# Weight loads cut in parts, a fourth slot for long rows, and short rows transposed by TensorE, in a two-branch decoder block

**Trace summary.** How to read it: one execution, slowest core, us unless ns; L and a number is a source line. 1 busy time by engine, 2 the same in 40 slices (tenths; PEclk the granted TensorE clock), 3 DMA queues, 4 the chain that set the end, 5 groups by cost and what they waited for, 6 DMA issues and landing times.

```text
span 2686.4 us, 45316 instructions; the slowest of 8 cores (2651.3 to 2686.4 us)
## 1 busy us (share of the span) xinstructions
PE 2400.5 (89%) x17056; PEld 1302.3 (48%) x17056; DVE 1419.3 (53%) x2948; ACT 1384.6 (52%) x2268; POOL 230.4 (9%) x434
## 2 busy tenths in 40 slices
PE   5888888877998999999978788888789989999998
PEld 3555555554444444444445555555544444444444
DVE  6877777874337432233146777777743373222212
ACT  5777777874227642254237677777732283112111
POOL 0211111110000000000011011111100000000000
PEclk9999899987999999999988999999789999999999
DMA  5597877767217874354246878877761177633322
GB/s 168 96 152 127 144 124 128 138 120 144 46 24 212 196 153 99 110 117 82 76 94 115 130 112 136 136 131 120 123 134 36 27 228 162 116 96 104 73 42 102
DMA packets 546372, 313.83 MB, mean 117 GB/s; under 512 B 504426, under 2 KB 504940, under 8 KB 540268
## 3 DMA queue, kind: packets, MB, share of 16 engines
q1 hardware_dynamic: 522796, 212.88, 38.0%
q0 software_dynamic: 23360, 98.06, 20.4%
HBM read 233.26 MB, written 33.55 MB: 99 GB/s over the span
## 4 chain that ended last, share of the span: by engine, by line
PE 61%; DMA 16%; SPq 8%; ACT 7%; DVE 5%; issue 4%; POOL 0%; DVEq 0%; ACTq 0%; POOLq 0%
PE ps L1230 22%; DMA probt<-prob 12%; PE ps L1245 11%; PE ps L1165 8%; SPq L1818 6%; PE ps L1184 4%; PE ps L1047 3%; ACT prob L1330 3%; PE ps L1022 3%; PE ps L1077 3%; PE ps L1088 3%; DMA xin<-x 2%; SPq L1828 1%; DVE srow L1553 1%; ACT junk L1258 1%
## 5 line engine op out<-in xcount | busy, mean ns | idle before, releaser
L1230 PE MATMUL ps<-reg,wgu 128*128 128x512 bf16 x2816 | 612.0, 379 | 0.0
L1330 ACT ACTIVATE prob<-srow,negmax 128x1536 bf16<-128x1536 f32 (+15 forms) x340 | 477.6, 1415 | 103.3 <-DVE srow L1553 57.8
L1230 PEld LDWEIGHTS ps<-reg,wgu 128*128 128x128 bf16 x2816 | 274.6, 98 | 326.6
L1047 PE MATMUL ps<-vv,probt 128*128 128x129 bf16 (+1 forms) x4352 | 287.4, 216 | 161.0 <-DMA probt<-prob 158.7
L1553 DVE TENSOR_SCALAR_CACHE_REDUCE srow<-ps 128x1024 f32<-128x1024 f32 (+7 forms) x340 | 376.0, 1108 | 88.8 <-PE ps L1022 71.0
L1022 PE MATMUL ps<-qk 80*128 80x512 bf16 (+3 forms) x1280 | 382.3, 373 | 37.5 <-DVE srow L1553 26.2
L1047 PEld LDWEIGHTS ps<-vv,probt 128*128 128x128 bf16 x4352 | 241.3, 103 | 246.9 <-DMA probt<-prob 205.1
L1683 DVE TENSOR_TENSOR actT<-ps,sg 128x512 bf16<-128x512 f32 x176 | 121.7, 691 | 408.3 <-PE ps L1230 392.7
L1245 PE MATMUL ps<-Wd,actT 128*128 128x512 bf16 x1408 | 306.5, 379 | 3.9 <-DVE actT L1683 3.9
L1077 PE MATMUL ps<-reg,wsl 128*128 128x512 bf16 x1024 | 302.1, 399 | 1.7 <-ACT qk L1316 1.5
L1414 ACT ACTIVATE sg<-ps 128x512 f32<-128x512 f32 x176 | 105.2, 598 | 370.6 <-PE ps L1230 370.4
(11 more groups left out here) (113 smaller groups left out, 2639.9 us busy)
## 6 DMA issues: line engine op xcount, KB each, us to landing
wgu<-w_gate_up POOLq DMA_DIRECT2D x44, 1024.0 KB, 9.4
xin<-x SPq DMA_DIRECT2D x51, 512.0 KB, 5.0
x1s<-tst SPq DMA_DIRECT2D x32, 512.0 KB, 3.6
xin<-x1s SPq DMA_DIRECT2D x32, 512.0 KB, 4.1
y<-tst SPq DMA_DIRECT2D x32, 512.0 KB, 2.9
wm<-w_merge POOLq DMA_DIRECT2D x16, 768.0 KB, 7.4
wsl<-w_groups POOLq DMA_DIRECT2D x15, 768.0 KB, 8.0
Wd<-w_down POOLq DMA_DIRECT2D x22, 512.0 KB, 11.8
```

The lines of the kernel that those rows point to most:

```text
L1047: ins = e.matmul(acc[:, c0:c0 + w], lhsT=PT[r.cls][r.pt_slot][:, kt, :], rhs=VV[g % 2][:, kt, v0:v0 + w], start=(a == 0 and kt == 0), stop ...
L1230: ins = e.matmul(ps[:, b0 + up, :], lhsT=wg[:, kc, w0:w0 + 128], rhs=h2T[:, kc, cs], start=(kc == 0), stop=(kc == 7))
L1330: ins = e.activation(out=PROB[r.cls][r.prob_slot][:, 0:r.width], in_=SROW[r.cls][r.s_slot][:, 0:r.width], func=AF.Exp, scale=-1.0, bias=NM ...
```

**Timings so far.**

- median of 3 runs: 2686.71 us (lowest 2679.22)
- profiled execution, its own time: 2687.9 us
- its span, slowest core: 2686.4 us
- TensorE busy: 2400.5 us (89%)
- VectorE, ScalarE busy: 1419.3 us, 1384.6 us
- transposes and other transfers of SyncE's queue: 38.0% of 16 DMA engines' span
- transfers of GpSimd's queue: 20.4%

**Computes.**

```python
proj = rms_norm(x, norm_mix_pre_g) @ w_in
mq, mk, mv, dq, dk, dv, ga, gb = jnp.split(proj, split_at, axis=-1)
ya = moba_attention(heads(mq), heads(mk), heads(mv), moba_slopes)     # softmax over own block and 3 chosen blocks of 256
a = softmax(q1 k1 + bias) - lam * softmax(q2 k2 + bias)               # causal, per block of 128 queries
yb = rms_norm(a @ v, diff_subln_g) * (1.0 - lam_init)
merged = sigmoid(ga) * (ya @ w_branch_a) + sigmoid(gb) * (yb @ w_branch_b)
x = x + rms_norm(merged @ w_out, norm_mix_post_g)
h = rms_norm(x, norm_ffn_pre_g)
x = x + rms_norm((silu(h @ w_gate) * (h @ w_up)) @ w_down, norm_ffn_post_g)
```

**Change tried.** Rows of tiles 0 to 3 are transposed by TensorE too, so 128 of a sequence's 256 rows remain with the DMA. Large rows get a fourth slot for `prob` and for `probt` in groups 0 to 5 (1 to 5 in the first sequence); they are the parts of the other sequence's big buffer that will hold outputs of groups 7 and 6. A row takes the slot that was used longest ago. The weights of a group come in six DMAs and each set of merge weights in three; in the attention stage part p of group g waits until piece 48*(g-2)+2+6*p of the scores has been moved out of PSUM. The waits on them are raised to match. The model's costs and constants change, and so the order of work on all engines.

```diff
-NDMA = 192
+NDMA = 128
...
-        self.by_dma = qt < 4 or qt >= 8
+        self.by_dma = qt >= 8
...
+def spare_slots(first, g, cls):
+
+    return 1 if cls == "large" and (g >= 1 or not first) and g <= 5 else 0
+
+
+def take(last, i, spare):
+
+    usable = last if spare else last[:-1]
+    slot = min(range(len(usable)), key=lambda j: -1 if last[j] is None else last[j])
+    before, last[slot] = last[slot], i
+    return slot, before
...
+    last_prob = {cls: [None] * (PROB_SLOTS[cls] + 1) for cls in PROB_SLOTS}
+    last_pt = {cls: [None] * (PT_SLOTS[cls] + 1) for cls in PT_SLOTS}
...
-                r.s_slot, r.prob_slot, r.pt_slot = (n % S_SLOTS[r.cls], n % PROB_SLOTS[r.cls], n % PT_SLOTS[r.cls])
+                r.s_slot = n % S_SLOTS[r.cls]
                 r.prev_s = before[n - S_SLOTS[r.cls]] if n >= S_SLOTS[r.cls] else None
-                r.prev_prob = before[n - PROB_SLOTS[r.cls]] if n >= PROB_SLOTS[r.cls] else None
-                r.prev_pt = before[n - PT_SLOTS[r.cls]] if n >= PT_SLOTS[r.cls] else None
+                r.prob_slot, r.prev_prob = take(last_prob[r.cls], r.i, spare_slots(first, r.g, r.cls))
+                r.pt_slot, r.prev_pt = take(last_pt[r.cls], r.i, spare_slots(first, r.g, r.cls))
...
+def weights_at(g, part):
+
+    return max(0, PIECES_PER_GROUP * (g - 2) + 2 + 6 * part) if g >= 2 else 0
+
+
+def merge_weights_at(i):
+
+    return PIECES_PER_GROUP * 7 + 3 + 7 * i
...
-    PLACES = {True: (0.022, 0.751, 0.8, 0.7, 0.478, 3.0, 4.692, 2.501, 0.77, 1.474),
-              False: (0.017, 0.79, 0.746, 0.67, 1.179, 1.381, 10.067, 3.603, 1.166, 1.329)}
+    PLACES = {True: (0.021, 0.79, 1.069, 0.581, -0.961, -3.737, 3.163, 2.632, 0.778, 1.325),
+              False: (0.045, 0.815, 0.812, 0.657, 0.106, 4.44, 9.074, 4.448, 1.145, 1.107)}
...
-        q["wl"] = [(0, ("wl", g)) for g in range(1, 8)] + [(0, ("wm", j)) for j in range(2)]
+        q["wl"] = [(weights_at(g, part) / PIECES_PER_GROUP, ("wl", g, part)) for g in range(1, 8) for part in range(6)]
+        q["wl"] += [(merge_weights_at(i) / PIECES_PER_GROUP, ("wm", i)) for i in range(6)]
...
-            self.dma = max(self.dma, start + 0.9) + 0.21 * n
-            done[step] = max(start + 1.7 + 0.175 * n, self.dma + 0.8) + self.SEM
+            self.dma = max(self.dma, start + 0.9) + 0.24 * n
+            done[step] = max(start + 1.7 + 0.175 * n, self.dma + 0.8) + 1.5
...
-            done[step] = self.run_for(eng, t, 3.0 if k == "wl" else 4.0) + 7.0
-            if k == "wl":
+            done[step] = self.run_for(eng, t, 0.6) + 5.0
+            self.dma = max(self.dma, start + 0.9) + (0.9 if k == "wl" else 1.7)
...
+    def prob_slot(seq, r):
+        spare = r.prob_slot == PROB_SLOTS[r.cls]
+        return REG[1 - seq % 2][:, 3, :] if spare else PROB[r.cls][r.prob_slot]
+
+    def pt_slot(seq, r):
+        if r.pt_slot == PT_SLOTS[r.cls]:
+            return REG[1 - seq % 2][:, 7, :].rearrange("p (k q) -> p k q", q=128)
+        return PT[r.cls][r.pt_slot]
...
-            ins = e.activation(out=PROB[r.cls][r.prob_slot][:, 0:r.width], in_=SROW[r.cls][r.s_slot][:, 0:r.width],
+            ins = e.activation(out=prob_slot(seq, r)[:, 0:r.width], in_=SROW[r.cls][r.s_slot][:, 0:r.width],
...
-        def group_weights(g):
-            e.dma_start(out=WSL[g % 2][:], in_=w_grp[g]).then_inc(s_wsl[g % 2], 16)
-
-        def next_weights(seq, g):
-
+        def group_weights(g, part):
+            i3, k0 = part // 2, 4 * (part % 2)
+            e.dma_start(out=WSL[g % 2][:, i3, k0:k0 + 4, :],
+                        in_=w_grp[g, :, i3, k0:k0 + 4, :]).then_inc(s_wsl[g % 2], 16)
+
+        def next_weights(seq, g, part):
+
+            if g >= 2 and part == 0:
+                made(e, seq, ("v", g - 2, 3))
+                if not is_diff(g):
+                    made(e, seq, ("ks", g - 2))
             if g >= 2:
-                made(e, seq, ("v", g - 2, 3))
-            if g >= 2 and not is_diff(g):
-                made(e, seq, ("ks", g - 2))
-            group_weights(g)
+                e.wait_ge(s_log, NPIECES * seq + weights_at(g, part))
+            group_weights(g, part)
...
-        def merge_weights(j):
-            e.dma_start(out=WM[j % 2][:], in_=w_mrg[j]).then_inc(s_wm[j % 2], 16)
+        def merge_weights(j, part):
+            c0 = 8 * part
+            e.dma_start(out=WM[j % 2][:, c0:c0 + 8, :], in_=w_mrg[j, :, c0:c0 + 8, :]).then_inc(s_wm[j % 2], 16)
...
-                    if what == 0:
-                        e.wait_ge(s_log, NPIECES * seq + PIECES_PER_GROUP * 7)
-                    merge_weights(what)
+                    e.wait_ge(s_log, NPIECES * seq + merge_weights_at(what))
+                    merge_weights(what // 3, (1, 2, 0)[what % 3])
...
-            e.dma_start(out=PT[r.cls][r.pt_slot][:, 0:n, :], in_=PROB[r.cls][r.prob_slot][:, 0:r.width],
+            e.dma_start(out=pt_slot(seq, r)[:, 0:n, :], in_=prob_slot(seq, r)[:, 0:r.width],
```

More of the change, by code:

```diff
@@ L431, in needs @@
         if kind == "wl":
-            g = step[1]
+            g, part = step[1:]
+            if part:
+                return []
             out = [("made", "v", g - 2, 3)] if g >= 2 else ([("nd", 7)] if self.first else [])
@@ L504, in place @@
             if k == "tr":
-                dur = 0.17 + 0.00084 * self.rows[step[1]].width
+                w = self.rows[step[1]].width
+                dur = 0.17 + 0.00084 * w if eng == "act" else 0.14 + 0.0006 * w
             end = self.run_for(eng, t, dur)
@@ L560, in place @@
         elif k in ("wl", "wm"):
-            done[step] = self.run_for(eng, t, 3.0 if k == "wl" else 4.0) + 7.0
-            if k == "wl":
+            done[step] = self.run_for(eng, t, 0.6) + 5.0
+            self.dma = max(self.dma, start + 0.9) + (0.9 if k == "wl" else 1.7)
+            if k == "wl" and step[2] == 5:
                 done["wsl", step[1]] = done[step]
@@ L565, in place @@
             done[step] = self.run_for(eng, t, 0.7) + 4.0
+            self.dma = max(self.dma, start + 0.9) + 1.7
         elif k == "ones":
@@ L928, in weights_landed @@
     def weights_landed(e, seq, g):
-        e.wait_ge(s_wsl[g % 2], 16 * (4 * seq + g // 2 + g % 2))
+        e.wait_ge(s_wsl[g % 2], 96 * (4 * seq + g // 2 + g % 2))
     def y_moved(e, seq, g):
@@ L1046, in weighted_sum @@
             for kt in range(r.qt + 1):
-                ins = e.matmul(acc[:, c0:c0 + w], lhsT=PT[r.cls][r.pt_slot][:, kt, :], rhs=VV[g % 2][:, kt, v0:v0 + w],
+                ins = e.matmul(acc[:, c0:c0 + w], lhsT=pt_slot(seq, r)[:, kt, :], rhs=VV[g % 2][:, kt, v0:v0 + w],
                                start=(a == 0 and kt == 0), stop=(a == 1 and kt == r.qt), skip_group_check=True)
@@ L1161, in program_pe @@
                     if c == 0:
-                        e.wait_ge(s_wm[j % 2], 16 * (4 * seq + j // 2 + 1))
+                        e.wait_ge(s_wm[j % 2], 48 * (4 * seq + j // 2 + 1))
                     for half in range(2):
@@ L1762, in program_pool @@
                 kind, what = step[:2]
+                if kind == "wl":
+                    next_weights(seq, what, step[2])
+                    continue
                 if kind == "mv":
                     second_half(seq, *step[1:])
-                elif kind == "wl":
-                    next_weights(seq, what)
                 elif kind == "bias":
@@ L1785, in program_pool @@
                 e.wait_ge(s_mb, 32 * seq + 4 * (j - 2) + 4)
-                merge_weights(j)
+                for part in range(3):
+                    merge_weights(j, part)
             e.wait_ge(s_mb, 32 * (seq + 1))
@@ L1802, in program_pool @@
                 e.wait_ge(s_tr, 16 * (seq + 1))
-                group_weights(0)
+                for part in range(6):
+                    group_weights(0, part)
         all_end(e)
```

**Forecast.** TensorE, busiest in attention and waiting mostly for transposed rows, was taken to bound it: 2686.7 - 40 (loads) - 12 (clock) - 30 (short waits) + 24 (blocks) + 12 (copies) = 2640.7 us; predicted 2640, range 2597 to 2683.

**Effect.** The kernel now needs 5.3% less time.

| | before | after |
|---|---|---|
| median | 2689.72 us (4 runs) | 2549.39 us (4 runs) |
| ratio after to before | | 0.9469, 95% interval 0.9416 to 0.9523 |
| span of the profiled execution | 2686.4 us | 2552.9 us |
| TensorE busy | 2400.5 us (89%) | 2373.1 us (93%) |
| mean granted clock of that core | 0.946 | 0.964 |

The kernel is 5.3% faster, 140 us. In one of the four runs of each kernel (2901.3 and 2822.7 us) the cores of one die ran at a lower granted clock, and such runs are left out of every ratio and interval. The spans of the two profiled executions differ by 133.5 us: 59.9 us of it is there when the first attention stage ends, and 139.5 us when the second does; the last merge and FFN give 6 us back. Between the stages little changes: the last gate and up matmul of the first sequence starts at 1271.9 us before and 1213.5 after, still 58.4 apart.

The account below looks back on a forecast made before the run.

Parts of the forecast that it names:

- The place: The two attention stretches, some 540 us each, where TensorE is busiest and most often waits for a transposed row.
- The faster outcome: Whole kernel: faster by over 2%, chance 0.42; within 2% had 0.52, slower by over 2% had 0.06.
- long ones behind weight loads: Attention: five group loads and two merge loads leave some 30 us a sequence; parts cut two thirds, 40 us over both.
- the many short ones: Attention: short waits from the transpose path's length, median 4.1 us; fourth slots and fewer queued row transposes save 30 us.
- the clock: Attention stretches: with fewer pauses the granted clock, 0.91 and 0.93, rises by about 0.01, saving 12 us of 1080.
- The short rows: SyncE's transpose queue in attention: a third of row transposes leave, only a tenth of blocks; within the 30 us term.
- The costs: Attention, both sequences: at most 24 us for TensorE's added transpose blocks, and 12 us charged for their copies.
- The copies out of PSUM: Attention, mostly ScalarE: some 0.41 us each for 64 rows, 52 us over both sequences, of which 12 us was charged.

**Why the prediction was wrong.**

**The place was right.** The forecast was 2640 us (range 2597 to 2683) by a gain in the attention stages. The kernel took 2549.4 us, 140 us less where 47 were forecast, and the gain was there when the second attention stage ended. The faster outcome had been given 0.42.

**Main cause.** Before, TensorE's matmuls stood idle for 158.7 us behind row transposes that a DMA made; after, for 19.9 us. With fewer pauses its granted clock rose in the two attention stages, from 0.91 to 0.95 and from 0.89 to 0.92, and all its work but the transposes took some 64 us less (53 us less without the fourth slots, where the trace is complete). Against these stand 36.5 us of new transposes on TensorE and 33 us of waits that grew elsewhere. That the faster clock follows from the shorter waits is argued, not shown: no run changed the one without the other.

No single part of the change did it. With one part taken back, the kernel lost, in points (1% of the time before): with short rows transposed by DMA again 3.1 (84 us), with the old planning constants 2.4 (65 us), with weights loaded whole 1.4 (39 us), with three slots in place of four about 0.7 (19 us). Each has an uncertainty of 15 to 18 us. They sum to about 7.7 where the whole change is 5.3, because who takes one part back loses some of what the others bring. The other direction agrees: the new constants alone on the kernel before brought 1.4 points, the short rows on TensorE 1.5 more, and the parts of the weights with the fourth slots the last 2.4. The order is the plainest case of parts that need one another: put alone on the kernel before, it cut TensorE's waits for rows to 87.2 us, but ScalarE's waits for a free `prob` slot rose from 69.1 to 105.0 us; with the short rows on TensorE too, these were 39.7 and 41.8 us.

**The first step that failed: how much of the row waits goes away.** The forecast split the waits into long ones behind weight loads, of which it took two thirds (40 us), and the many short ones, for which it took 30 us in all. It so left about 90 of 158.7 us standing, and 139 us went. It treated each wait as the length of one path, and the median path did not get shorter: 4.1 us before, 4.6 after. What did change is how far ahead the order asks for a row: the product with the values stands 7.6 pieces of scores behind the row's last score before and 10.2 after. The forecast gave the diff's new planning constants no term at all. The kernel before with these constants alone (10.1 pieces) took 38 us less. The constants move more than this distance, and no run moved it alone; that it is what counts in them is argued. It is not enough by itself: with the short rows back on the DMA the order asked even later, 10.8 pieces, and 84 us were lost. The forecast also read 178.2 us of idle time in the first stage, where matmuls alone had 75.5; the other 102.1 are weight loads, which wait beside them in part. (Over the whole execution the two sum to 363.8 us, more than all of TensorE's idle time, 285.9.)

**The second step that failed: the clock.** It was to rise by 0.01 for 12 us. It rose by 0.03 to 0.04 in the attention stages, which by the forecast's own rate is an estimate of 36 to 48 us, and the busy time of unchanged work fell by 53 to 64. Of the 87 us by which the profiled spans beat the forecast, this term is about half. Between 300 and 450 us the clock was 0.99 where it had been 0.91, that is nearly all at 2.4 GHz. The other direction of it shows behind a long wait of before: between 565 and 580 us TensorE was busy for 3.94 of 15 us and its granted clock was 0.69, a mean over its two levels of 1.2 and 2.4 GHz. The Trainium skill, in "TensorE: Matmul & The Clock Gate", section "Part 1: The HAM clock gate", says that the gate sets the clock by how busy TensorE has lately been; these rows agree. The idle time that goes takes slow matmuls with it.

**The short rows were priced by their blocks, a tenth of all, and not by what they hold up.** Handing them back to the DMA cost 84 us. Their number in the one queue explains a part: 96 extra transposes that nobody waited for cost 18 us with one block each and 22 us with one to four (each to some 15 or 17 us), so a transpose holds the queue for some 1.3 to 1.4 us, with one block as with one to four. Their few slots explain another: two more each, taken from the long rows, won 0.9 points back. The rest stays open. The Trainium skill, in "DMA: Bandwidth & Descriptors", section "Rules for kernel authors", says of many small transfers that under 64 KB one is paying mostly overhead. By that rule a one-block row of 32 KB is mostly overhead; the two runs agree, since one block and one to four cost the same within their intervals.

**The weight loads were sized about right, in part by luck.** Forecast: 40 us over both sequences. Weights whole again in the new order: 39 us, to some 18. But the reason was too simple. The parts were worth that beside the other changes; with whole loads only two of the six loads of the first stage had a wait over 4 us behind them, and matmuls waited 22 us more for rows, not 39.

**The costs.** TensorE's transposes went from 72.7 to 109.2 us, 36.5 us more where at most 24 was reckoned, from 0.61 us for eight blocks in one uninterrupted run; over all of them, the 320 new ones took 114 ns each and not 76. The copies out of PSUM took 54.5 us more (52 reckoned). The transposes are in the sum above. Of the copies no loss shows: ScalarE's 54 us fit into the 60 us that it no longer waits for slots (69.1 to 8.9 us). No run had the copies alone, so that they cost nothing is argued.

**What to carry to other kernels.**

Where the busiest engine waits often and briefly for a latency of 4 us, look first at how far ahead the fixed order asks for the data: slack in the order, slots to hold it and a queue that is not full work together, and what each is worth depends on the others. Price small entries of an in-order queue by number and by who stands behind them, not by bytes. Expect a long wait that goes to pay twice, as idle time and as clock, and read the clock over the whole stage. Do not take a named wait for the gain: here 139 us of it went, but only 106 us of idle time. And a change of planning constants in a diff is a change of the kernel: count where the consumer stands behind the producer, before and after.

**What the runs showed of the hardware.**

A DMA transpose of one 128 x 128 block on SyncE's queue, from SBUF to SBUF, held the queue for 1.34 us (median of 96, from 1.10 to 4.05) and landed 3.3 us after issue (median); with one to four blocks in turn it was 1.40 and 3.6 us. The rows of nine to sixteen blocks in the kernel after held it for 1.59 us and landed after 4.8 (medians of 212). The size shows little in the latency, and between one block and one to four not at all in the kernel's time. And 96 one-block transposes with no one waiting for them still cost 18 us (3 to 34), 0.2 us each, on a core whose TensorE is busy for 93% of the span.
